# One 8 KB gather per pick for the u and v rows, and rounds of four picks in the expert layer

### What is the reference?

```python
def one_block(args):                       # 128 tokens: tb (128,1024), eb and gb (128,8,16)
    tb, eb, gb = args
    u = u_experts[eb]                      # one 4 KB row for each token, head and pick
    act = jax.nn.gelu(jnp.einsum('thkd,td->thk', u, tb), approximate=False)
    w = (gb * act).astype(tb.dtype)
    return jnp.einsum('thk,thkd->td', w, v_experts[eb])     # another 4 KB row
...
h = h + peer_ffn(a, ...)
return rmsnorm(h, g_final)
```

### What does the change do?

The two tables are laid side by side before the launch (16,384 rows of 2048 floats), and one gather of 128 rows of 8 KB brings u and v of a pick. The ring is 8 slots of 8 KB, and a slot is free only after the sum of its pick. The picks go in rounds of four: the dots of a round alternate on VectorE with the sums of the round before, and gelu and gates act on four picks at a time. The memory for the larger ring comes from the weight ring (4 to 3 slots), the scratch area, the diagonals (8 to 4) and the area that holds the gathers' descriptors (set to 8192 bytes; it was left at its default). Several trunk tiles move to memory shared with others.

```diff
-W_SLOTS = 4
-ROWS = 12
-UNROLL = 3
+W_SLOTS = 3
+MEM_FIRST = 1 if len(GROUPS[0]) == 1 else 2
+ROWS = 8
+UNROLL = 2
+BATCH = 4
+BATCHES = TOPK // BATCH
-HEAD_STEPS = 2 * TOPK + 1
+BATCH_STEPS = 2 * BATCH + 1
+HEAD_STEPS = BATCHES * BATCH_STEPS
-DVE_ROWS = TOPK + len(DVE_PICKS)
+DVE_ROWS = len(DVE_PICKS)
+DIAGS = PE_ROWS // 2
+DMA_SCRATCH = 8192
-SCRATCH = 3840
+SCRATCH = 1920
...
+def step_kind(step):
+    q, i = divmod(step, BATCH_STEPS)
+    if i == 1:
+        return "weigh", q, None
+    if i == BATCH_STEPS - 1:
+        return "sum", q, BATCH - 1
+    if i == 0:
+        return "dot", q, 0
+    return ("sum", q, i // 2 - 1) if i % 2 == 0 else ("dot", q, i // 2)
...
-        rows = sb("rows", [P, ROWS, D])
+        rows = sb("rows", [P, ROWS, 2 * D])
...
-        diag = sb("diag", [P, PE_ROWS, P])
+        stage = sb("stage", [P, 2, TOPK], U32)
+        diag = sb("diag", [P, DIAGS, P])
...
-        mp = cut(GMAX, QR + KVR + ROPE)
-        lora_t = cut(5, P)
+        mp = mix[:, :, D - (QR + KVR + ROPE):]
+        lora_t = probs[:, 1:3, :].rearrange("p a b -> p (a b)")[:, 0:5 * P].rearrange("p (c n) -> p c n", c=5)
...
@@ VectorE @@
+                kind, q, i = step_kind(step)
+                if kind == "dot":
+                    k = q * BATCH + i
+                    s = head.slot(k)
+                    dve.wait_ge(row_in[s], head.landed(k))
+                    nc.vector.tensor_tensor_reduce(out=rows[:, s, 0:D], in0=rows[:, s, 0:D], in1=t_cur[:, :],
+                                                   scale=1.0, scalar=0.0, op0=ALU.mult, op1=ALU.add,
+                                                   accum_out=dots[:, k:k + 1]).then_inc(dotted, 1)
+                    return
+                head, q = head.batch_before(q)
...
+                if kind == "weigh":
+                    dve.wait_ge(gelu_ready, head.times(BATCHES, q + 1))
...
+                    nc.vector.tensor_tensor(pick_w[:, q * BATCH:(q + 1) * BATCH], acts[:, q * BATCH:(q + 1) * BATCH],
+                                            g_n, ALU.mult).then_inc(weights_ready, 1)
...
+                k = q * BATCH + i
+                if k in DVE_PICKS:
+                    s = head.slot(k)
+                    dve.wait_ge(dve_summed, head.times(DVE_ROWS, DVE_ROWS + DVE_PICKS.index(k)))
+                    nc.vector.scalar_tensor_tensor(h_sb[:, b, :], rows[:, s, D:], pick_w[:, k:k + 1], h_sb[:, b, :],
+                                                   ALU.mult, ALU.add).then_inc(dve_summed, 1)
...
@@ GpSimd @@
-                for kind, (stage, table) in enumerate(((stage_u, t["u_experts"]), (stage_v, t["v_experts"]))):
-                    nc.gpsimd.tensor_copy(stage[:, :], picks).then_inc(stage_step, 1)
...
+                nc.gpsimd.tensor_copy(stage[:, at_stage, :], picks).then_inc(stage_step, 1)
+                pool.wait_ge(stage_step, head.times(1, 1))
+                for k in range(TOPK):
+                    s = head.slot(k)
+                    slot_free(head, k)
+                    pool.sem_inc(row_claimed, 1)
+                    nc.gpsimd.indirect_dma_start(
+                        rows[:, s, :], None, t["uv"],
+                        bass.IndirectOffsetOnAxis(ap=stage[:, at_stage, k:k + 1], axis=0)).then_inc(row_in[s], 16)
...
-    nc = bacc.Bacc("TRN2", target_bir_lowering=False, num_devices=1)
+    nc = bacc.Bacc("TRN2", target_bir_lowering=False, num_devices=1, dynamic_dma_scratch_size=DMA_SCRATCH)
...
+    arrays["in_uv"] = np.concatenate([inputs["u_experts"][0], inputs["v_experts"][0]], axis=1)
```

More of the change, by code:

```diff
@@ L184 @@
 LATE = (0, 1, 2, 3, 5, 7, 9, 11)
-assert UNROLL * 2 * TOPK % ROWS == 0
-assert all(len(g) == 2 for g in GROUPS)
+assert UNROLL * TOPK % ROWS == 0
+assert all(len(g) <= 2 for g in GROUPS[:-1])
+assert BATCH_STEPS * (BATCH - 1) < HEAD_STEPS
 class Head:
@@ L198, in times, with slot, landed, before @@
         return self.turn * (UNROLL * per_head) + (self.at * per_head + more)
[L200 to L205, removed]
+    def slot(self, k):
+        return (self.at * TOPK + k) % ROWS
+    def landed(self, k):
+        return self.turn * (16 * UNROLL * TOPK // ROWS) + 16 * ((self.at * TOPK + k) // ROWS + 1)
+    def before(self):
+        return Head(self.at - 1, self.turn)
+    def batch_before(self, q):
+        return (self, q - 1) if q else (self.before(), BATCHES - 1)
+def step_kind(step):
[7 more added lines that the diff above has]
+    return ("sum", q, i // 2 - 1) if i % 2 == 0 else ("dot", q, i // 2)
+TAKE_STEP = BATCH_STEPS + 1
 def in_loops(eng, first, last, body):
@@ L223, in places_of, with share @@
     kinds = (["mp"] * 3 + (["pre"] * 2 + ["mla"] * H) * nb + ["ret"] * (RH * nb) + ["gap"] * 3 + ["add"] * 4
-             + ["gap"] + ["x"] * (XH * nb) + ["gap"] + ["add"] * 4 + ["gap"] * 2 + ["choose"] * (4 * PH))
-    return kinds + ["late"] * PH if g == len(GROUPS) - 1 else kinds
+             + ["gap"] + ["x"] * (XH * nb) + ["gap"] + ["add"] * 4 + ["gap"] * 2 + ["choose"] * ((nb + 2) * PH))
+    return kinds + ["late"] * (PH * (nb - 1)) if g == len(GROUPS) - 1 else kinds
 def step_plan():
-    places = [[(g, i, SHARES[kind]) for i, kind in enumerate(places_of(g))] for g in range(len(GROUPS))]
+    def share(g, kind):
+        return SHARES[kind] * (len(GROUPS[g]) / 2 if kind in ("mp", "add") else 1)
+    places = [[(g, i, share(g, kind)) for i, kind in enumerate(places_of(g))] for g in range(len(GROUPS))]
     starts = [places_of(g).index("choose") + 3 for g in range(len(GROUPS))]
@@ L258, in late_plan, with key_slot @@
     last = len(GROUPS) - 1
-    out = {(g + 1, i): (h, GROUPS[g][1]) for g in range(last) for h, i in enumerate(LATE)}
+    out = {(g + 1, i): (h, GROUPS[g][1]) for g in range(last) if len(GROUPS[g]) == 2 for h, i in enumerate(LATE)}
     first = places_of(last).index("late")
-    out.update({(last, first + h): (h, GROUPS[last][1]) for h in range(PH)})
+    out.update({(last, first + j * PH + h): (h, b) for j, b in enumerate(GROUPS[last][1:]) for h in range(PH)})
     return out
+def key_slot(h, b):
+    blocks = next(g for g in GROUPS if b in g)
+    j = b - blocks[0]
+    return 1 + h + PH * (j - 1) if j else 0
 class Signal:
@@ L313, in build_trunk @@
         gate = sb("gate", [P, NBLK * PH, TOPK])
[L314 to L317, removed]
-        diag = sb("diag", [P, PE_ROWS, P])
+        mem_rows = rows[:, 1, :].rearrange("p (m d) -> p m d", m=MT)
+        mem_t = rows[:, 2, :].rearrange("p (c n) -> p c n", n=MEM)
+        stage = sb("stage", [P, 2, TOPK], U32)
+        diag = sb("diag", [P, DIAGS, P])
         dots = sb("dots", [P, TOPK])
@@ L435, in build_trunk @@
         stage_step = sem("stage_step")
-        dve_used = sem("dve_used")
-        pe_used = sem("pe_used")
+        dotted = sem("dotted")
+        dve_summed = sem("dve_summed")
+        pe_summed = sem("pe_summed")
         diag_ready = sem("diag_ready")
@@ L474, in expert_step @@
             def expert_step(head, step, start=False, stop=False):
-                k = step - TOPK - 1
+                kind, q, i = step_kind(step)
+                if kind != "sum":
+                    return
+                head, q = head.batch_before(q)
+                k = q * BATCH + i
                 if k not in PE_PICKS:
@@ L479, in expert_step @@
                 nth_pick = PE_PICKS.index(k)
-                s = head.slot(TOPK + k)
+                s = head.slot(k)
                 pe.wait_ge(diag_ready, head.times(PE_ROWS, nth_pick + 1))
-                pe.wait_ge(row_in[s], head.landed(TOPK + k))
                 for i in range(2):
-                    ins = pe.matmul(banks[SUM_BANK + i][:, :], diag[:, nth_pick, :],
-                                    rows[:, s, i * 512:(i + 1) * 512], start=start, stop=stop)
-                ins.then_inc(pe_used, 1)
+                    ins = pe.matmul(banks[SUM_BANK + i][:, :], diag[:, nth_pick % DIAGS, :],
+                                    rows[:, s, D + i * 512:D + (i + 1) * 512], start=start, stop=stop)
+                ins.then_inc(pe_summed, 1)
             place = [0]
@@ L493, in experts @@
                     n, step = divmod(at_step, HEAD_STEPS)
-                    start = n % PH == 0 and step == TOPK + 1 + PE_PICKS[0]
+                    first_of_block = n % PH == 0
+                    if step_kind(step)[0] != "sum" or (n == 0 and step < BATCH_STEPS):
+                        continue
+                    k = BATCH * step_kind(step)[1] - BATCH + step_kind(step)[2]
+                    start = first_of_block and k == PE_PICKS[0]
                     if start and n:
                         pe.wait_ge(sum_taken.sem, n // PH)
-                    expert_step(Head(n), step, start, n % PH == PH - 1 and step == 2 * TOPK)
+                    stop = first_of_block and k + TOPK == PE_PICKS[-1]
+                    expert_step(Head(n), step, start, stop)
             def hook(g):
                 later.extend(plan[(g, place[0])])
```

(140 more changed lines are left out.)

47 lines of the change are left out of this document (25 added, 22 removed).

### What does the profiler show before the change?

One profiled execution on the slowest core, in us unless ns is written; L12 is line 12 of the kernel. 1 busy time (PEld: TensorE's weight loads), 2 busy tenths in 40 slices (PEclk: granted clock), 3 DMA queues, 4 the chain that ended last, 5 costly groups with the idle time before them and its releaser, 6 DMA issues. The chain is left out here.

```text
span 2066.4 us, 17787 instructions
## 1 busy us (share of the span) xinstructions
PE 1251.2 (61%) x4342; PEld 810.3 (39%) x4342; DVE 1419.2 (69%) x3044; ACT 372.6 (18%) x916; POOL 1222.3 (59%) x1092
## 2 busy tenths in 40 slices
PE   7899889465566477886767866644433333443333
PEld 6588777342343233664545544422211111111111
DVE  1214322799889977877766677889888985665666
ACT  4421122011123232221112111111110110000101
POOL 0000000576556777766767776777777777777775
PEclk9899999777778688997988978777766666777677
DMA  6233222799878899998999998999999999999997
GB/s 222 82 123 123 102 92 103 293 364 323 281 261 309 319 357 348 355 347 331 401 331 381 355 400 323 352 321 340 329 322 340 339 323 338 387 370 334 336 376 308
DMA packets 165981, 621.92 MB, mean 301 GB/s; under 512 B 23184, under 2 KB 23440, under 8 KB 156944
## 3 DMA queue, kind: packets, MB, share of 16 engines
q0 software_dynamic: 147456, 536.94, 70.7%
q1 hardware_dynamic: 18448, 84.06, 10.9%
HBM read 618.83 MB, written 2.10 MB: 300 GB/s over the span
## 5 line engine op out<-in xcount | busy, mean ns | idle before, releaser
L484 PE MATMUL bank<-rows,diag 128*128 128x512 f32 x1024 | 548.2, 684 | 617.6 <-ACT diag L911 435.7
L1551 POOL DMA_INDIRECT rows<-in_u_experts,stage_u x512 | 605.7, 1183 | 227.4 <-issue 133.8
L1551 POOL DMA_INDIRECT rows<-in_v_experts,stage_v x512 | 589.9, 1152 | 217.5 <-issue 137.8
L1218 DVE CUSTOM_DVE_ANT_0 rows<-rows,t_cur 128x1024 f32<-128x1024 f32 x512 | 607.0, 1225 | 88.4 <-DMA rows<-in_u_experts,stage_u 82.3
L484 PEld LDWEIGHTS bank<-rows,diag 128*128 128x128 f32 x1024 | 211.3, 218 | 919.2 <-issue 383.8
L1235 DVE SCALAR_TENSOR_TENSOR h_sb<-rows,pick_w,h_sb 128x1024 f32<-128x1024 f32 x256 | 329.3, 1286 | 142.0 <-DMA rows<-in_v_experts,stage_v 135.2
L1544 POOL COPY stage_u<-expert 128x16 uint32 (+1 forms) x32 | 13.8, 432 | 383.5 <-DVE expert L1324 383.4
L562 PE MATMUL bank<-a_t,w_ring 128*128 128x256 f32 x768 | 175.6, 389 | 8.9 <-DVE a_t L1184 4.8
L562 PEld LDWEIGHTS bank<-a_t,w_ring 128*128 128x128 f32 x768 | 149.9, 196 | 34.6 <-issue 14.2
L548 PE MATMUL bank<-w_ring,a_t 128*128 128x256 f32 (+1 forms) x704 | 151.5, 377 | 2.8 <-DVE a_t L1184 2.5
L548 PEld LDWEIGHTS bank<-w_ring,a_t 128*128 128x128 f32 x704 | 132.1, 193 | 23.3 <-issue 6.7
(11 more groups left out here) (146 smaller groups left out, 1205.3 us busy)
## 6 DMA issues: line engine op xcount, KB each, us to landing
w_ring<-in_w SPq DMA_DIRECT2D x70, 1024.0 KB, 7.0
rows<-in_u_experts,stage_u POOLq DMA_INDIRECT x512, 6.2
rows<-in_v_experts,stage_v POOLq DMA_INDIRECT x512, 6.2
w_ring<-in_w SPq DMA_DIRECT2D x4, 576.0 KB, 5.5
h_sb<-in_x SPq DMA_DIRECT2D x4, 512.0 KB, 5.9
out<-h_sb SPq DMA_DIRECT2D x4, 512.0 KB, 6.5
w_ring<-in_w SPq DMA_DIRECT2D x2, 640.0 KB, 8.6
rows<-in_mem SPq DMA_DIRECT2D x2, 512.0 KB, 14.4
```

What stands on the lines that cost most here:

```text
L484: ins = pe.matmul(banks[SUM_BANK + i][:, :], diag[:, nth_pick, :], rows[:, s, i * 512:(i + 1) * 512], start=start, stop=stop)
L1218: nc.vector.tensor_tensor_reduce(out=rows[:, s, :], in0=rows[:, s, :], in1=t_cur[:, :], scale=1.0, scalar=0.0, op0=ALU.mult, op1=ALU.add, ...
L1551: nc.gpsimd.indirect_dma_start(rows[:, s, :], None, table[0], bass.IndirectOffsetOnAxis(ap=stage[:, k:k + 1], axis=0)).then_inc(row_in[s], 16)
```

### How long did it take before?

| | before |
|---|---|
| median of 3 runs | 2090.15 us |
| profiled execution, its own time | 2068.68 us |
| its span | 2066.4 us |
| busy: TensorE / VectorE / ScalarE / GpSimd | 61% / 69% / 18% / 59% |
| gather queue: packets, MB, share of 16 engines | 147456, 536.94, 70.7% |
| weights and activations queue: the same | 18448, 84.06, 10.9% |

### What was predicted before the run?

The prediction took the DMA engines to bound the kernel from about 400 us: 2090 - 50 (rate) + 17 (depth) + 10 (opening and drain) = 2067, stated as 2065 us, 8 times in 10 between 1970 and 2170.

### Did it help?

The kernel now needs 14.3% more time.

The kernel after takes 2380.85 us (median of four, 2374.20 to 2389.45) beside 2084.48 us for the kernel before in the same measurement. The ratio is 1.143, 95% interval 1.136 to 1.150: 14% slower.

A forecast was written before the change was run, and what follows sets the result against it.

The forecast's parts named there:

- The depth: In the gather ring: coarser refills and slots held about 14 of a lap's 24 us cost one DMA-share point, +17 us.
- The strongest case against the forecast: Bound stretch: two gathers in flight and late-freed slots leave DMA dry 4 to 5 points more, 2170 us; slower by over 1%: 0.34.
- What bounds the kernel: From about 400 us to the end: the DMA engines, 93% busy under the trunk and 96% with expert work alone.
- GpSimd's halved work gives nothing: Expert gathers: halving GpSimd's 1,024 gathers of 1.18 us is off the path that sets the end, so gives nothing by itself.
- The rate: In the 1,660 us bound by DMA: larger packets move bytes 3% faster, -50 us.
- The descriptor area: For gathers in flight: half the area leaves two of double size instead of some four, the same bytes in coarser steps.
- The opening: Before the DMA-bound stretch: three weight slots and shared tiles cost perhaps 5 us.
- the drain of the last round: At the kernel's end: finishing the last round of picks costs 5 us.

### Why the prediction missed

The main cause: a slot of the ring is now held from its gather to the sum of its pick, one round of four after the dot, so slots come free late and the DMA engines stood idle 347 us more. With u and v gathered into slots that each come free after their own use, and all else of the change kept, the kernel took 2089.64 us, ratio 1.006 to the kernel before; with rounds of two in place of four, 2111.03 us, ratio 1.011; the change as made, 2380.85 us, ratio 1.143.

- **The depth, one point of DMA share or +17 us: this is the step that failed.** The prediction counted that a slot would be held for about 14 of the 24 us that a turn of the ring takes, and then charged one point. Between 400 and 1600 us the share fell by 19 points, from 0.92 to 0.73. What was left out is that the 14 us hold only while nothing but DMA sets the pace. In the round that was read from the trace, gelu, gates, diagonal and sums each stand in line behind other work on ScalarE, VectorE and TensorE, and the gates also behind the next round's first dot, which itself waits for a row: four picks took 19.8 us, where their 4.2 MB at the 355 GB/s of the kernel before (1700 to 2000 us) need some 12. A turn of the ring is two such rounds, some 40 us in place of 24. The strongest case against the forecast had late slots in it, but beside only two gathers in flight, and priced at 4 to 5 points and 2170 us: the right rival in one half, and about a quarter of its size.
- **What bounds the kernel: right in part.** The prediction said the DMA engines from 400 us on, by shares of 0.93 under the trunk and 0.96 without it. The loss did come as idle DMA time. But in the kernel before, with expert work alone, GpSimd had no time left either: of 300 us it was busy 230, 56 went in the gaps of 0.30 us after each gather, and under 4 in waits for a slot. The prediction read the busy time alone, 77 of 100 us. The 1.5 us a gather that it gave to the DMA engines are also the 1.48 us that GpSimd took to issue one. Such issue, back to back, brought 355 GB/s; the same 4 KB gathers brought 416 GB/s at a share of 1.02 over 50 us of the kernel with u and v in slots of their own, in which GpSimd's gathers took 0.98 us on the mean. So the DMA engines were not at their limit at 0.96.
- **GpSimd's halved work gives nothing: not borne out.** In the change as made it lay hidden behind 1,268 us of GpSimd's waits for slots. But with slots freed by the same rule and each filled by two gathers of 4 KB in place of one of 8 KB, the kernel took 2499.43 us, 119 us more. The larger packet may have a part in that; no run separates the two.
- **The rate, +3% or -50 us: the size is off, and differs with the stage.** DMA busy time fell by 31 us of 1,686. In the change's own last stage the engines moved 333 GB/s at a share of 0.89, 374 for a full share, and the kernel before 360 at 0.96, 375: no difference. But with rounds of two, the same 8 KB gathers ran at 425 to 427 GB/s at full share, 18% above the 360 of before, and the stage took 341 us in place of 387. How much of that is the larger packet, and how much that GpSimd issues half as many, was not separated; the 416 GB/s with 4 KB rows speaks for the issue. The Trainium skill (DMA: Bandwidth & Descriptors, section "Where 436 GB/s comes from") puts the ceiling of the fabric at 435 GB/s, and this trace stays just below it. By the same section of the Trainium skill the HBM side binds a transfer from HBM at about 358 GB/s for a core, though it calls a measurement of 425 GB/s near the fabric's rate; the 426 measured here, with one core at work, is above the 358 and the measurement decides.
- **The descriptor area: wrong.** The prediction expected half the area to leave two gathers under way. With the area back at 16384 bytes the kernel took 2387.17 us, no faster. With rounds of two and the smaller area, from 1800 to 2000 us, 81 gathers were issued and landed 9.4 us after their issue (median), so some 3.8 were under way, at 426 GB/s.
- **The opening, +5 us: about right.** The first experts are chosen at 379.3 us in place of 375.2, and the trunk's part of the change alone on the kernel before measured 1.002 (0.999 to 1.005). The +5 us for the drain of the last round were not taken apart.
- **Not in the sum at all:** more activation table loads, 135 in place of 65. With the gelu left out, which takes away all but 18 of them, the kernel took 2344.44 us, about 36 us less. One load took 1,283 ns in the trace, the figure that the Trainium skill gives (ScalarE: Activation LUTs, section "What ACT_TABLE_LOAD costs").

That the 8 KB gather itself is to blame is shown false by the same 2499.43 us for two 4 KB gathers into a held slot. Moving TensorE's sums five steps earlier in its program did not help either (2424.89 us): GpSimd's wait for TensorE shrank by 78 us, its wait for VectorE grew by 142, and trunk products then waited behind the sums. How the 270 us between rounds of four and of two divide between fewer picks held and a shorter loop was not taken apart. More than eight slots of 8 KB with rounds of four were not tried.

### What carries over to other kernels?

Price a buffer ring by bytes times time held, from issue to release, and count in that time every engine's other work that stands in line before the release; where the ring's lap is hardly longer, the queue behind it runs dry. Joining two loads that are used at different times makes the earlier one wait in memory for the later use: first shorten the distance between the two uses, then join the loads. If the engine that issues transfers waits, look at the DMA share of the same stretch before giving the wait a price. If it never waits for a buffer, add the gaps between its issues to its busy time before calling it idle: here 77% busy was an engine with no time left, and a DMA share of 0.96 was not a full queue.

### What did the runs show of the hardware?

- With 8 KB rows and a queue that never ran dry, the core's sixteen DMA engines gathered 425 to 427 GB/s from HBM over four windows of 50 us, from 1800 to 2000 us; with 4 KB rows and GpSimd issuing one gather after another the stage had run at 350 to 360 GB/s and a share of 0.95 to 0.96 in the kernel before, and one stretch of 50 us in the kernel with split slots reached 416 GB/s at a share of 1.02. So the rate is not proportional to the share of busy time: 374 GB/s for a full share where it was 0.89, some 420 where it was full.
- Halving the area for gather descriptors, from 16384 to 8192 bytes, gave no difference to be seen (2387.17 beside 2380.85 us with the larger and the smaller area), and with 8192 bytes some 3.8 gathers of 8 KB rows were under way at once.
- A gather of 128 rows takes GpSimd 0.93 to 0.94 us at its shortest, whether the rows have 4 or 8 KB, and 0.30 us follow before the next, not counted as busy. The mean of one does not follow the DMA share: 1.11 us at 0.73, 1.10 us at 0.96, 1.16 us at 1.01.
